# A hybrid Fourier / recurrent / retrieval layer: normalizing the next block's tokens before the current block is modulated

### Which function is being tuned?

```python
hx = modulate(rmsnorm(x, norm1_g[l]), sh1_x, sc1_x)      # h * (1 + scale) + shift
hc = modulate(rmsnorm(ctx, norm1_g[l]), sh1_c, sc1_c)
fx, ux, gx = jnp.split(hx @ w_in[l], split_pts, axis=-1)  # (8192, 1024) @ (1024, 1536)
fc, uc, gc = jnp.split(hc @ w_in[l], split_pts, axis=-1)  # 256 context tokens
...
# then: Fourier mix of fx, convolution and RG-LRU scans of ux, gelu(gx),
# output projection, residual, PEER retrieval, final RMS norm
```

### What was edited?

Normalization is split off from the transposes. `norm_part(blk)` loads and normalizes all tiles of a block into four of eight new bf16 buffers `xs1a`. It is called once for block 0 ahead of the loop, and then in each block for the next one, between the transposes of the current block and its modulation.

```diff
+            xs1a = [S.sbuf("xs1a%d" % i, [128, D], BF16) for i in range(8)]
...
+            def norm_part(blk):
+                tok0, ntile, _, _ = blk_geom(blk)
+                tiles = []
+                for tt in range(ntile):
+                    xb = load_x(xf[tok0 + tt * 128: tok0 + (tt + 1) * 128, :])
+                    r = rms_rstd(xb[:], xb, D)
+                    xsb = xs1a[(blk % 2) * 4 + tt]
+                    ACT(xsb[:], xb[:], AF.Copy, [xb, r], [xsb], scale=r[:])
+                    tiles.append(xsb)
+                return tiles
+
+            nxt_tiles = norm_part(0)
             for blk in range(17):
...
+                tok0, ntile, Am, Sm_col = blk_geom(blk)
                 ntok = ntile * 128
                 hb = hxT[blk % 2]
+                cur_tiles = nxt_tiles
                 for tt in range(ntile):
-                    xb = load_x(xf[tok0 + tt * 128: tok0 + (tt + 1) * 128, :])
-                    norm_transpose(xb, PB[0:4], tt * 128)
+                    xsb = cur_tiles[tt]
+                    for bk in range(4):
+                        outs = []
+                        for jj in range(2):
+                            j = bk * 2 + jj
+                            o = PB[bk][:, :].bitcast(BF16)[:, jj * 512 + tt * 128: jj * 512 + tt * 128 + 128]
+                            outs.append((o, xsb[:, j * 128:(j + 1) * 128], ident_b[:]))
+                        TR(outs, [xsb, ident_b], [PB[bk]])
+                if blk + 1 < 17:
+                    nxt_tiles = norm_part(blk + 1)
                 for j in range(8):
                     src = PB[j // 2][:, :].bitcast(BF16)[:, (j % 2) * 512:(j % 2) * 512 + ntok]
                     VTS(hb[:, j, 0:ntok], src, Am[:, j:j + 1], modT[:, j, Sm_col:Sm_col + 1], ALU.mult, ALU.add,
```

More of the change, by code:

```diff
@@ L378, in build, with blk_geom @@
             k_f = k_u = k_g = k_p = 0
+            xs1a = [S.sbuf("xs1a%d" % i, [128, D], BF16) for i in range(8)]
+            def blk_geom(blk):
+                if blk == 0:
+                    return 0, 2, A1c, 1
+                return CTX + (blk - 1) * 512, 4, A1x, 0
+            def norm_part(blk):
[9 more added lines that the diff above has]
+            nxt_tiles = norm_part(0)
             for blk in range(17):
[L380 to L383, removed]
+                tok0, ntile, Am, Sm_col = blk_geom(blk)
                 ntok = ntile * 128
                 hb = hxT[blk % 2]
+                cur_tiles = nxt_tiles
                 for tt in range(ntile):
-                    xb = load_x(xf[tok0 + tt * 128: tok0 + (tt + 1) * 128, :])
-                    norm_transpose(xb, PB[0:4], tt * 128)
+                    xsb = cur_tiles[tt]
[8 more added lines that the diff above has]
+                    nxt_tiles = norm_part(blk + 1)
                 for j in range(8):
```

### What does the profiler show before the change?

How to read it: one execution, slowest core, us unless ns; L and a number is a source line. 1 busy time by engine, 2 the same in 40 slices (tenths; PEclk the granted TensorE clock), 3 DMA queues, 4 the chain that set the end, 5 groups by cost and what they waited for, 6 DMA issues and landing times.

```text
span 11570.4 us, 164333 instructions; the slowest of 8 cores (11479.6 to 11570.4 us)
## 1 busy us (share of the span) xinstructions
PE 6924.0 (60%) x37968; PEld 3812.2 (33%) x37968; DVE 5981.6 (52%) x18963; ACT 2861.4 (25%) x4882; POOL 224.5 (2%) x404
## 2 busy tenths in 40 slices
PE   7661112222334667776766776677776766766667
PEld 6230000000112334343333433334343443433334
DVE  0110234444144766556676556766556665566762
ACT  0330235444120222212122121221212122121221
POOL 0111000000100000000000000000000000000000
PEclk7775556666556788697887879768787787978879
DMA  4227950000414254453534535344453544535347
GB/s 127 98 98 99 119 78 29 27 28 26 127 54 131 82 163 136 132 182 110 174 120 133 175 121 185 112 133 158 128 181 105 162 132 136 180 115 172 124 135 221
DMA packets 704355, 1431.28 MB, mean 124 GB/s; under 512 B 80848, under 2 KB 106576, under 8 KB 700880
## 3 DMA queue, kind: packets, MB, share of 16 engines
q1 hardware_dynamic: 670512, 1254.98, 34.7%
q0 software_dynamic: 32928, 165.78, 7.6%
HBM read 1417.37 MB, written 151.52 MB: 136 GB/s over the span
## 4 chain that ended last, share of the span: by engine, by line
PE 22%; DVE 20%; issue 12%; DMA 12%; ACT 2%; DVEq 1%; SPq 1%; ACTq 0%; POOLq 0%
PE pb L244 22%; DMA UTb<-ULb 10%; DVE lt L232 5%; DVE Wtb L229 3%; DVE rt L225 2%; DVE S2big L769 1%; DVE cand L229 1%; DVEq L153 1%; SPq L238 1%; DVE Iu L766 1%; DMA xt<-X1d 1%; DVE Vv L763 1%; DVE Pu L786 1%; DVE Vv L772 1%; DVE Iu L775 1%
## 5 line engine op out<-in xcount | busy, mean ns | idle before, releaser
L244 PE MATMUL pb<-Vcb,Wtb 128*128 128x512 bf16 x8192 | 2288.2, 405 | 915.8 <-DVE Wtb L229 600.5
L244 PE MATMUL pb<-h2T,UTb 128*128 128x256 bf16 x16384 | 2310.2, 289 | 433.3 <-DMA UTb<-ULb 406.5
L229 DVE TENSOR_TENSOR Wtb<-gab,G_all 128x256 bf16<-128x256 bf16 x2048 | 1196.9, 587 | 1738.3 <-ACT gab L221 1674.1
L244 PEld LDWEIGHTS pb<-h2T,UTb 128*128 128x128 bf16 x16384 | 1630.7, 103 | 1271.9 <-issue 934.4
L221 ACT ACTIVATE gab<-pb 128x256 bf16<-128x256 f32 x2048 | 777.8, 383 | 4377.3 <-PE pb L244 2210.8
L244 PE MATMUL pb<-lt,rt 128*128 128x128 bf16 x4096 | 1085.5, 265 | 869.4 <-DVE lt L232 481.6
L232 DVE SCALAR_TENSOR_TENSOR lt<-iota_b,IGT 128x128 bf16<-128x128 bf16 x4096 | 1402.4, 342 | 0.1
L244 PEld LDWEIGHTS pb<-Vcb,Wtb 128*128 128x128 bf16 x8192 | 779.2, 101 | 1731.2 <-issue 1326.3
L244 PE MATMUL pb<-UC,lw 128*128 128x512 f32 (+1 forms) x544 | 377.3, 858 | 1557.6 <-DVE UC L232 1557.6
L225 DVE TENSOR_SCALAR rt<-iota_b,IGT 128x128 bf16<-128x128 bf16 x4096 | 1005.3, 245 | 0.0
L221 ACT ACT_TABLE_LOAD x407 | 522.2, 1283 | 1831.7 <-PE pb L244 928.5
(11 more groups left out here) (137 smaller groups left out, 5493.0 us busy)
## 6 DMA issues: line engine op xcount, KB each, us to landing
UTb<-ULb SPq DMA_DIRECT2D x2048, 256.0 KB, 3.7
Vcb<-Vb SPq DMA_DIRECT2D x2048, 256.0 KB, 3.3
xt<-xf SPq DMA_DIRECT2D x66, 512.0 KB, 3.2
ULb<-UL POOLq DMA_DIRECT2D x32, 1024.0 KB, 158.6
Vb<-Vt POOLq DMA_DIRECT2D x32, 1024.0 KB, 159.2
UU<-Ud SPq DMA_DIRECT2D x64, 512.0 KB, 3.5
xt<-X1d SPq DMA_DIRECT2D x64, 512.0 KB, 5.1
wm<-wmod SPq DMA_DIRECT2D x12, 2048.0 KB, 9.3
```

Of the source, the lines that this page charges most:

```text
L229: return S.op(eng, lambda e: e.tensor_tensor(out=out_, in0=in0, in1=in1, op=op), reads, writes)
L244: inst = e.matmul(o, lhsT=l, rhs=r, start=st, stop=sp)
```

### What were the times without the change?

| | before |
|---|---|
| median of 3 runs | 11576.44 us (11576.14 to 11583.14) |
| profiled execution, its own time | 11571.97 us |
| its span, slowest core (all cores 11479.6 to 11570.4) | 11570.4 us |
| 222 to 950 us, which holds the stage: PE / DVE / ACT busy | 444.22 / 129.41 / 273.50 us |
| granted TensorE clock in that stretch | 0.76 |
| DMA share in that stretch, and rate | 0.28, 98 GB/s |

### Did it help?

About level: a run takes 0.34% less time than it did.

The changed kernel takes 11525.6 us (median of 21 runs, 11493.88 to 11556.94), the kernel before 11567.97 us (22 runs, 11527.59 to 11593.43). The ratio is 0.9966 with a 95% interval from 0.9955 to 0.9976: faster by 28 to 52 us, 39 us in the middle.

What follows compares the result with a forecast made beforehand. No single engine was taken to bound the input stage, but a serial chain in each block. Savings of 26, 10 and perhaps 4 us sum to 40 us, giving 11536 us, range 11517 to 11556 us.

Steps and rivals of the forecast that it cites:

- Engines run in the order of issue, so normalization does not overlap with the matmuls: Input stage: ScalarE normalizes at the same place, VectorE does the next block's four reciprocals first; modulation starts near 610.8, not 612.62.
- 1.85 us a block over 14 blocks, 26 us: Input stage, blocks 3 to 16: last scaling and transpose leave the path before modulation, each normalization 1.85 us cheaper, 26 us.
- The last block, 10 us: Input stage, last block: no normalization before its modulation, so some 4 us of transposes instead of 14.2 us, 10 us saved.
- About 4 us at the start, between the first context matmul and block 1: Input stage, from first context matmul (247.3) to block 1's modulation (265.8): ready tiles should give perhaps 4 us.
- Later stages pass it on: After the input stage: later stages are unchanged and should pass on the 40 us saved.
- The way to slower, a clock that stays low after a longer silence, 72 us: TensorE idling before blocks: 24 more slow matmuls in 15 blocks add 72 us, about 11608 us; chance of slower 0.03.

### Why was the prediction right, and where a term was off?

The forecast was 11536 us, 40 us below the 11576 us then known. Measured were 11525.6 us and a ratio that stands for 39 us; of the 10 us between the two times, 8.5 lie in the kernel before, whose median over more runs is 11567.97 us. The main cause is the one it gave. In the input stage, normalization still runs between a block's matmuls and the next modulation, not under the matmuls, and only its tail left the chain. The wait from matmul end to modulation fell from 14.18 to 12.14 us in 14 blocks, and to 1.56 us ahead of the last block, 28.6 and 12.6 us. Three experiments bear it out. With the eight new buffers but each block normalizing for itself, the ratio to the kernel before was 0.9996 and the wait 14.07 us. With the next block's normalization issued behind the modulation, the median wait was 1.56 us and the ratio 0.9891. With the modulation made to wait for the last scaling too, the wait was 13.55 us and the ratio 0.9977.

**Engines run in the order of issue, so normalization does not overlap with the matmuls: right.** ScalarE normalized at the same place as before, and VectorE began to modulate 0.1 us after the start of the last reciprocal of the next block. Issuing the next block's normalization behind the modulation, which changes the order on VectorE alone, took 10.6 us from each wait. The Trainium skill (TensorE: Matmul & The Clock Gate, section "Architectural detail: the array is 16× 32×32, not 1× 128×128") says that the queues of ScalarE and VectorE are strictly first in, first out; these traces agree, with a modulation whose transposed input was ready 10 us before it ran.

**1.85 us a block over 14 blocks, 26 us: right, a little small.** It was 2.04 us, 28.6 us in all. The scaling with its signals is 1.41 us of it, the transposes 0.52 us, and 0.11 us come with the eight buffers. By its own numbers the forecast had 1.82 us (612.62 - 610.8), with the modulation 0.11 us behind the end of the last reciprocal; it begins 0.06 us ahead of that end.

**The last block, 10 us: too small, 12.6 us.** The sum took 0.98 us for eight transposes, the duration in the gaps of the kernel before. Straight behind matmuls, 32 of them take 1.95 us, half of that, and modulation starts 0.23 us before they are done.

**About 4 us at the start, between the first context matmul and block 1: this step failed.** That stretch did shrink, by 2.7 us (18.5 to 15.8). The forecast had nothing change ahead of it, but the first context matmul itself comes 5 us later, 29.4 us behind the first sum of squares where it was 24.2. It waits for the input weights, whose transfer went from 29.2 to 34.2 us because more tiles of x are loaded beside it. With each block normalizing for itself the transfer took 28.4 us, and with the prefetch issued behind the modulation 34.2 us: it goes with the prefetch, not with the place of the reciprocals. The start was a loss of 2 to 3 us. The Trainium skill (DMA: Bandwidth & Descriptors, section "Issuing engines are not separate DMA queues") says that DMAs started by different engines run on the same 16 DMA engines and interleave; the 5 us agree with that.

**Not in the sum: the matmuls of a block.** They took 23.69 us before and 23.48 us after on core 6, 3.4 us over 16 blocks; why, no run shows. Terms: 28.6 + 12.6 + 2.7 + 3.4 = 47.3 us, less 5 for the weights, 42 us, and on six cores the stage ends 42.4 us earlier. That the sum came out at 40 is owed to misses of either sign, so the closeness of the number is in part luck.

**Later stages pass it on: right, as far as the runs tell.** The stage gives 42 us on six cores, the whole kernel 28 to 52 us. The agreement may be closer than it has to be: with the normalization issued behind the modulation the stage gave 90 us (938.2 to 848.2) and the ratio stands for 126 us, which was not explained.

**The way to slower, a clock that stays low after a longer silence, 72 us: it did not come.** TensorE was silent for 15.6 us in one stretch, yet from the end of the modulation to the 33rd matmul a block took 8.95 to 9.10 us on the six cores at the usual pace, against 9.15 to 9.29 us before (means of each core). The forecast's fear rested on one block before that had been among the quickest, 0.263 us a matmul. Extra transposes in the gap took 0.2 us more off that stretch and left the kernel's time where it was (ratio 0.9964). Two cores did run matmuls 0.269 us apart instead of 0.219, at a granted clock of 0.81 where others had 1.00, and reached the end of the stage 34 and 43 us later than the mean of the other six. But two cores each did that too with each block normalizing for itself (14.07 us waits, transposes spread as before) and with extra transposes in the gap. And four cores of the kernel before ran at 0.81 for 786 to 1015 us each in later stages. So it needs neither the prefetch nor the silence. What brings it on stays open, and so do its share of the spread of the runs and whether the change makes it more frequent in this stage.

### What carries over to other kernels?

On engines that run in the order of issue, a prefetch overlaps only if none of its steps stands, on any engine, ahead of work that is ready. Here four reciprocals of 0.16 us held back a modulation by 10.6 us; look for the small helper on the third engine before counting on an overlap. Then go on to the next engine in the chain: with the reciprocals behind the modulation, 6.7 of the 10.6 us came back inside the matmuls, because the evictions stood behind the prefetched normalization on ScalarE. Loads that a prefetch pulls forward may land beside a transfer that somebody waits for, so look at the first iteration by itself.

### What did the runs show of the hardware?

- Two cores of a die can share a third pace of TensorE, between the usual two. In one and the same stage cores of one die showed 512-column matmuls 0.219 us apart at a granted clock of 1.00 (2.4 GHz) and 0.269 us apart at 0.81, while matmuls just after a gap are about 0.43 us apart at 0.50 (1.2 GHz). The pair was cores 0 and 1 in the changed kernel, 2 and 3 with each block normalizing for itself, 4 and 5 with extra transposes. In a later stage of the kernel before, from 4625 to 4715 us, cores 6 and 7 had 0.81 and core 4 had 1.00; from 8350 to 8400 us all four cores of that die had 0.81. The Trainium skill (TensorE: Matmul & The Clock Gate, Part 1, section "Seeing it yourself") tells of a peak-current limit that takes a whole die to 13/16 of the clock. The granted clock and the ratio of the two spacings, both 0.81, agree with 13/16. But in the input stage two cores of the die had it and the other two did not, and by the page's rule all four should.
- A 3072 KB transfer of weights took 5 us longer (29.2 to 34.2 us) when seven loads of 512 KB instead of three were issued beside it.
- The same 32 transposes took 1.95 us right behind matmuls, and 4 times 0.98 to 1.01 us in bursts of eight with pauses.
